# A two-block sequence model in fp32r on one core: remainders a tile behind, signal rows in pairs, the last projection in token halves

## The chip, the core and the metric

The kernel runs on one core of a Trainium2 chip. TensorE (PE) does the matmuls, VectorE (DVE), ScalarE (ACT) and GpSimd (POOL) the rest, SyncE (SP) issues most DMAs. The metric is the device time of one launch in microseconds (us), lower is better.

## The reference

Input `x` is 1024 tokens of 1024 channels, all float32. Two blocks follow each other.

```python
# block 1
h = rmsnorm(x, norm_mix)
z = short_conv(h @ w_in + b_in); x0, x1, v = split(z, 3)
s = v * x1
g = hyena_filter(...)            # three sin layers of width 64, decay, L1 norm
y = irfft(rfft(s) * rfft(g)) + s * skip
x = x + (y * x0) @ w_out + b_out
x = x + (silu(r @ w_gate) * (r @ w_up)) @ w_down     # r = rmsnorm(x), hidden 2816
x = rmsnorm(x, norm_final)
# block 2, conditioned on c, with a context of 256 tokens
hc = rmsnorm(ctx) * (1 + scale_c) + shift_c
hx = rmsnorm(x) * (1 + scale_x) + shift_x
q, k, v, low-rank decays, gates = hx @ w_in (and hc @ w_in for the context's states)
o = bidirectional chunked gated linear attention, 4 heads
merged = sig(gA) * ((norm(o) * silu(zA)) @ w_a) + sig(gB) * ((pool(u) * silu(zB)) @ w_b)
x = x + gate_x * (merged @ w_out)
out = rmsnorm(x, final_norm)
```

## The kernel before

Channels lie on the 128 partitions, tokens along the free dimension: an activation is 8 tiles (k-tiles) of [128, 1024]. A **panel** is 1024 x 128 weights, which give one output tile. Precision comes from splitting: weights into `whi` and `wlo`, activations into `H[:, 0]` and `H[:, 1]` (a rounded part and a remainder, "hi" and "lo"), and each k-tile of a panel is six matmuls of 512 columns (`panel_mm`, L1248). A panel comes by a DMA from SP into `wraw`, and POOL casts it (`whi`, L1191; L1179 for the first two) and subtracts (`wlo`, L1193; L1181), in two buffers: the split of panel n waits until panel n-2 is done (`panel_done`). Every engine runs its own hand-written list in order and they meet at semaphores; PSUM has four slots of [128, 1024], and job j uses slot j mod 4 after job j-4 was evacuated (`free`, `evac`).

The places that the change touches:
- **Start.** ACT makes the hi tile of each x tile (L1582) and its square (L1563), DVE the lo tile (L2005) and the running sum of squares (L1938), alternately per tile. PE runs panel `zin0` as the lo tiles come (L1248), sums over partitions (`norm_sums`, L1270), `zin1`, then spreads the reciprocal root over partitions (`norm_spread`, L1279), which ACT copies to `R1`. The signal rows (`z_tile`, L2034 and L2035, in buffer `zp`; `conv`, L2041 and L2043) need `R1`. Between them stand the three layers of the filter (`mlp`, L1287 on PE; `argument`, L1993 to L2001 on DVE; the sine on ACT), and from the second z panel group on the jobs of `ztap`: z panels, and filter taps (L1317).
- **wout** (`output`): panels 0 and 1 run interleaved over the k-tiles 5, 6 and 7, since the lo tiles (L2136) come one by one.
- **Last down panel group** (`down2`): DVE adds the output tile to X (L2262), waits for two squares of ACT (L1802, L1805), adds them to two sums (L1938 twice), waits for `gx_hi` (L1806), makes the lo tile `gx_lo` (L2268). PE then runs the low-rank panel over x (`lrx`), `norm_sums` of two sums, the rest of `lrx`, `norm_spread`, 16 small matmuls for a shift (L1519), and the same panel over the context (`lr`, HCH and HCL). ACT copies the spread to `ROTK` (`R3`, L1813); DVE and ACT make the second block's hi and lo tiles (L2287, L1817, L2292) and the low-rank rows `LRT`, on which the first matmuls of the heads wait (L512).
- **End** (`wout2`): eight panels of 1024 tokens; DVE evacuates into XN (L2393), ACT squares (L1753), DVE adds (L1938); then the sum (L1270), the reciprocal root (ACT L1568 and L1569 with a table load, DVE L1944 to L1947), the spread (L1279), eight tiles (L1968), and their stores on ACT's queue. Before it, DVE scales eight residual tiles by the first block's norm straight from PSUM (L2384).

## Time and profile before

| | |
|---|---|
| median of 3 runs | 2433.01 us (2432.05 to 2435.51) |
| profiled execution | 2434.14 us, span of the trace 2432.3 us |
| PE busy | 2364.2 us, 97% of the span, mean granted clock 0.987 |
| DVE, ACT, POOL busy | 1111.7, 610.6, 658.3 us |

PE is nearly always busy, so time is to be found where it isn't, and where its matmuls run at the lower of its two clock levels. Busy times of the other engines matter only where PE waits for them. A row of the timeline gives start, duration, engine, line, output<-inputs, count, and in brackets the idle time ahead of it with what ended that.

### The profile page before, as it was taken

The page shows a single profiled execution, that of the slowest core. Times are in us where ns is not written, and L with a number is a line of the kernel's source. Part 1 is how long each engine was busy: PE and PEld are TensorE (multiplying, and loading weights), DVE is VectorE, ACT ScalarE, POOL GpSimd, SP SyncE. Part 2 cuts the span into 40 slices and gives each one's busy share as a digit, 9 for nine tenths or more (in the row PEclk, how much of TensorE's full clock was granted, in tenths as well). Part 3 has the DMA queues.
Part 4 walks back from the last instruction along what each step waited for, and adds up shares of the span by engine and source line. Part 5 has one row for each costly group of instructions (what it writes and reads, how often), then busy time and mean ns, then how long its engine had stood idle before and what let it go on. Part 6 is the DMA issues. An engine that isn't in the chain of part 4 may idle for free.

```text
span 2432.3 us, 29258 instructions
## 1 busy us (share of the span) xinstructions
PE 2364.2 (97%) x11724; PEld 1905.9 (78%) x11724; DVE 1111.7 (46%) x1141; ACT 610.6 (25%) x679; POOL 658.3 (27%) x380
## 2 busy tenths in 40 slices
PE   7999999899999999999998999999999999999996
PEld 5666773478888888888887988888897877778885
DVE  6756445542762165313366826372732134400543
ACT  4333323512110001002133636362622011111101
POOL 2212210233333333323342212212222333322321
PEclk9999999999999999999998999999999999999998
DMA  4133239512221222112112102120215211112231
GB/s 156 51 122 123 82 138 353 206 44 78 95 91 47 87 78 103 44 42 78 43 61 112 43 26 64 36 69 26 78 34 190 98 66 57 57 44 78 89 118 69
DMA packets 77549, 211.66 MB, mean 87 GB/s; under 512 B 24214, under 2 KB 28120, under 8 KB 77210
## 3 DMA queue, kind: packets, MB, share of 16 engines
q1 hardware_dynamic: 64794, 172.72, 20.7%
q10 hardware_dynamic: 8288, 29.36, 3.2%
q0 software_dynamic: 4384, 8.40, 1.1%
q8 instruction: 61, 1.00, 0.2%
q14 instruction: 22, 0.18, 0.0%
HBM read 165.36 MB, written 40.37 MB: 85 GB/s over the span
## 4 chain that ended last, share of the span: by engine, by line
PE 75%; DVE 3%; ACT 1%; issue 1%; DVEq 0%; POOL 0%; ACTq 0%; POOLq 0%
PE ps L1248 63%; PE ps L555 5%; DVE T L1938 1%; PE ps L1543 1%; PE ps L602 1%; PE ps L623 1%; PE ps L584 1%; PE ps L621 1%; PE ps L622 1%; PE ps L1270 1%; DVE X L2262 0%; DVE XN L1968 0%; PE ps L1279 0%; PE ps L512 0%; ACT T L1802 0%
## 5 line engine op out<-in xcount | busy, mean ns | idle before, releaser
L1248 PE MATMUL ps<-H,whi 128*128 128x512 f32 x4000 | 1084.9, 393 | 13.0 <-DVE H L2005 10.0
L1248 PEld LDWEIGHTS ps<-H,whi 128*128 128x128 f32 x4000 | 752.3, 189 | 188.6 <-issue 25.2
L1248 PE MATMUL ps<-H,wlo 128*128 128x512 f32 x2000 | 618.8, 391 | 0.0
L1191 POOL CAST whi<-wraw 128x1024 fp32r<-128x1024 f32 x174 | 183.3, 1053 | 1565.7 <-PE ps L1248 831.6
L1193 POOL TENSOR_TENSOR wlo<-wraw,whi 128x1024 fp32r<-128x1024 f32 x178 | 452.2, 2541 | 47.0 <-ACT whi L698 33.1
L1248 PEld LDWEIGHTS ps<-H,wlo 128*128 128x128 f32 x2000 | 377.3, 189 | 79.3
L1248 PE MATMUL ps<-A,whi 128*128 128x512 f32 x1472 | 396.0, 391 | 7.5 <-DVE A L2322 4.9
L1248 PEld LDWEIGHTS ps<-A,whi 128*128 128x128 f32 x1472 | 277.4, 189 | 66.1 <-issue 5.3
L1248 PE MATMUL ps<-A,wlo 128*128 128x512 f32 x736 | 227.5, 390 | 0.0
L1248 PEld LDWEIGHTS ps<-A,wlo 128*128 128x128 f32 x736 | 138.8, 189 | 29.0
L2178 DVE TENSOR_TENSOR T<-ps,T 128x1024 f32<-128x1024 f32 x22 | 26.9, 1224 | 155.8 <-PE ps L1248 155.8
L2262 DVE TENSOR_TENSOR X<-ps,X 128x1024 f32 x24 | 29.3, 1223 | 143.1 <-PE ps L1248 142.7
L1767 ACT ACTIVATE A<-T 128x1024 f32 (+1 forms) x22 | 23.3, 1061 | 232.8 <-DVE T L2181 232.8
L2181 DVE TENSOR_TENSOR T<-T,T 128x1024 f32<-128x1024 f32 x22 | 73.6, 3345 | 2.5 <-ACT T L1764 1.4
L2198 DVE CUSTOM_DVE_ANT_0 T<-mw,crep 128x1024 f32<-128x1024 f32 x48 | 72.6, 1513 | 2.8 <-ACT crep L1781 0.7
L1938 DVE TENSOR_TENSOR T<-T,T 128x1024 f32<-128x1024 f32 x40 | 61.4, 1534 | 23.1 <-ACT T L1753 11.5
L555 PE MATMUL ps<-whi,H 128*128 128x256 f32 x512 | 64.4, 284 | 1.8 <-ACT whi L698 1.8
L555 PEld LDWEIGHTS ps<-whi,H 128*128 128x128 f32 x512 | 62.5, 192 | 2.6 <-issue 2.1
L2370 DVE TENSOR_TENSOR T<-X,ps 128x1024 f32<-128x1024 f32 x8 | 9.8, 1221 | 119.6 <-PE ps L1248 119.6
L1764 ACT ACTIVATE T<-T 128x1024 f32<-128x1024 f32 x22 | 23.3, 1061 | 158.8 <-DVE T L2176 158.8
L2034 DVE TENSOR_SCALAR zp<-cst,vec 128x2 f32<-128x2 f32 x24 | 8.7, 362 | 108.9 <-PE ps L1248 105.3
L925 DVE TENSOR_TENSOR T<-T,T 128x1024 f32<-128x1024 f32 x4 | 4.9, 1225 | 102.6 <-ACT T L753 102.6
(345 smaller groups left out, 2343.6 us busy)
## 6 DMA issues: line engine op xcount, KB each, us to landing
wraw<-in_panels SPq DMA_DIRECT2D x181, 512.0 KB, 3.5
mw<-in_modp SPq DMA_DIRECT2D x24, 512.0 KB, 3.5
g<-gsp SPq DMA_DIRECT2D x16, 512.0 KB, 3.7
gr<-g SPq DMA_DIRECT2D x16, 512.0 KB, 9.4
bs<-s SPq DMA_DIRECT2D x16, 512.0 KB, 9.5
YB<-yi POOLq DMA_DIRECT2D x14, 512.0 KB, 8.9
X<-in_xT SPq DMA_DIRECT2D x4, 1024.0 KB, 9.8
s<-sa SPq DMA_DIRECT2D x8, 512.0 KB, 2.6
```

Source lines behind the costliest of these rows:

```text
L555: last = mm(p(u)[:, t * DV:(t + 1) * DV], operand(act, a, k, (t0 + t) * P, P), w[:, :, k, :], start=(k == 0 and a == 0 and w is whi), stop ...
L584: last = mm(chunk(p(14 + dr), c), chunk(KD[dr], c), chunk(QD[dr], c), start=True, stop=True)
L602: last = mm(p(u)[:, (c % 4) * DV:(c % 4 + 1) * DV], KDT[dr][:, c, :], V[:, c, :], start=True, stop=True)
L621: mm(o, V[:, c, e * P:(e + 1) * P], chunk(SCO[0], c), start=True, stop=False)
L1191: nc.gpsimd.tensor_copy(whi[:, s, :, :], wraw[:, s, :, :]).then_inc(hi_made, 1)
L1193: nc.gpsimd.tensor_tensor(wlo[:, s, :, :], wraw[:, s, :, :], whi[:, s, :, :].bitcast(F32), ALU.subtract).then_inc(split_made, 1)
L1248: last = mm(p[:, c * step:(c + 1) * step], w[:, ws, k, :], operand(act, a, k, c * step, step), start=(q == 0 and w is whi and a == 0), sto ...
L1938: V_.tensor_tensor(acc, acc, tile, ALU.add).then_inc(n.acc, 1)
L2178: V_.tensor_tensor(TT[2][:, :], ps[us][:, :], TT[3][:, :], ALU.mult).then_inc(evac[us], 1)
L2181: V_.tensor_tensor(TT[2][:, :], TT[2][:, :], TT[0][:, :], ALU.mult).then_inc(ff_prod, 1)
L2198: i_ = V_.tensor_tensor_reduce(mprod[:, :], mw[f % 2][:, :], crep[:, w * D:(w + 1) * D], 1.0, 0.0, ALU.mult, ALU.add, macc[:, f % 8, w:w + 1])
L2262: V_.tensor_tensor(x, ps[slot(ph, u)][:, :], x, ALU.add).then_inc(evac[slot(ph, u)], 1)
```

## The change

1. **Start.** The constants `vec` are loaded before panel 0, and x tiles 0 and 1 by a DMA each (before: one for both). ACT makes all eight hi tiles first, then casts panel 1's `whi`, and DVE makes all eight lo tiles, then panel 1's `wlo`; POOL has only panel 0 there. Squares and sums come after. PE runs `zin1` ahead of the sums and splits `zin2` around the spread; the second filter layer's matmuls follow `zin2`, the third's the first z panel of `ztap`. ACT, not DVE, evacuates the filter layers with scale and bias (`filter_layer`, `fbf`). The first four signal rows go in pairs, with a second row buffer `zq`.
2. **wout**: panels 0 and 1 interleave in two parts, k-tiles 0 to 4 and 5 to 7.
3. **Last down group**: DVE makes the lo tile of the tile before between its addition to X and the sums of squares (`down_out`, `gx_low`), in a loop written out. PE runs the context's `lr` panel right behind the last down panel, then two k-tiles of `lrx`, the sums, six k-tiles.
4. **End**: the eight panels are run twice, each over 512 tokens (`CLOSING`), so eight panels are loaded and split again. The first half's sum stands behind panel 10 of 16, its spread behind panel 12, and its tiles and stores lie beside the rest. XN shares X's place, the residual tiles are loaded one by one by ACT while `mixb` runs, and DVE scales each beside its panel from a copy in TT[3]. Second-half stores go out on SP and ACT in turn.

```diff
-PHASES = [("mlp0", 1, 0), ("zin0", 1, 1), ("norm1", 1, 0), ("zin1", 1, 1), ("mlp1", 1, 0), ("zin2", 1, 1),
-          ("mlp2", 1, 0), ("zin3", 1, 1), ("ztap", len(ZTAP), len(ZPANELS)), ("sfwd", len(SFWD), X0_SFWD),
+PHASES = [("mlp0", 1, 0), ("zin0", 1, 1), ("zin1", 1, 1), ("norm1", 1, 0), ("zin2", 1, 1), ("mlp1", 1, 0),
+          ("zin3", 1, 1), ("mlp2", 1, 0), ("ztap", len(ZTAP), len(ZPANELS)), ("sfwd", len(SFWD), X0_SFWD),
...
-           ("pool", 24, 16), ("gb", 8, 8), ("mixb", 8, 8), ("normf", 1, 0), ("wout2", 8, 8), ("norm4", 1, 0)]
+           ("pool", 24, 16), ("gb", 8, 8), ("mixb", 8, 8), ("normf", 1, 0), ("woa", 8, 8), ("wob", 2, 2), ("norm4", 1, 0), ("woc", 6, 6), ("norm5", 1, 0)]
+CLOSING = [("woa", _u, 0, _u) for _u in range(8)] + [("wob", _u, 1, _u) for _u in range(2)]
+CLOSING += [("woc", _u, 1, 2 + _u) for _u in range(6)]
...
-        XN = at("XN", [P, KT, T], RA)
+        XN = X
...
 @block.sync
+            sp.dma_start(vec[:, :], d["vec"]).then_inc(vec_in, 16)
             panel(0, 0)
-            sp.dma_start(vec[:, :], d["vec"]).then_inc(vec_in, 16)
-            for k in range(4):
+            for k in range(2):
+                sp.dma_start(X[:, k, :], xv[:, k, :]).then_inc((cx_in, x_in[0])[k], 16)
+            for k in range(1, 4):
                 sp.dma_start(X[:, 2 * k:2 * k + 2, :], xv[:, 2 * k:2 * k + 2, :]).then_inc(x_in[k], 16)
...
+            for n in range(NSPLIT - KT, NSPLIT):
+                sp.wait_ge(split_made, n - 1)
+                panel(n, n % 2, n - KT)
+            for k in range(KT):
+                sp.wait_ge(n4.h, k + 1)
+                sp.dma_start(out[k * P:(k + 1) * P, 0:TH], XN[:, k, 0:TH]).then_inc(out_st, 16)
...
 @block.tensor
             project("zin0", 0, (n1.lo, 0))
             pe.wait_ge(const_in, 16)
+            project("zin1", 0)
             norm_sums("norm1", (TT[2], n1, KT + 2))
-            project("zin1", 0)
+            project("zin2", 0, part=range(KT - 4))
             norm_spread("norm1", n1, nr)
+            project("zin2", 0, part=range(KT - 4, KT))
             pe.wait_ge(filt_in, 208)
             mlp("mlp1", 0, fw2, fh, (sin_made, 1))
-            project("zin2", 0)
-            mlp("mlp2", 0, fw3, fh, (sin_made, 2))
             project("zin3", 0)
...
                     panel_mm(ps[slot("ztap", o)], j % 2, H, T, 8).then_inc(panel_done, 1)
+                    if o == 0:
+                        mlp("mlp2", 0, fw3, fh, (sin_made, 2))
...
-            for part in (range(KT - 3), range(KT - 3, KT - 2), range(KT - 2, KT - 1), range(KT - 1, KT)):
+            for part in (range(KT - 3), range(KT - 3, KT)):
                 for u in range(2):
                     output(u, part)
...
-            panel_mm(ps[slot("lrx", 0)], ws, H, T, 8, (gx_lo, gx0), part=range(KT - 3))
+            free("lr", 0)
+            pe.wait_ge(ncx.lo, KT)
+            panel_mm(ps[slot("lr", 0)], ws, HC, TC, 8).then_inc(lrc_done, 1)
+            panel_mm(ps[slot("lrx", 0)], ws, H, T, 8, (gx_lo, gx0), part=range(2))
             norm_sums("norm3s", (TT[3], n3, KT + 1), (TT[2], nf1, KT + 1))
-            panel_mm(ps[slot("lrx", 0)], ws, H, T, 8, (gx_lo, gx0), part=range(KT - 3, KT)).then_inc(aux_done, 1)
+            panel_mm(ps[slot("lrx", 0)], ws, H, T, 8, (gx_lo, gx0), part=range(2, KT)).then_inc(aux_done, 1)
...
-            last.then_inc(shift_made, 1)
-            free("lr", 0)
-            pe.wait_ge(ncx.lo, KT)
-            panel_mm(ps[slot("lr", 0)], ws, HC, TC, 8).then_inc(panel_done, 1)
+            last.then_inc(panel_done, 1)
...
+            closing(*CLOSING[0], range(KT - 1))
+            closing(*CLOSING[1], range(2))
+            closing(*CLOSING[0], range(KT - 1, KT))
+            closing(*CLOSING[1], range(2, KT))
+            for j in CLOSING[2:10]:
+                closing(*j)
+            half_sums("norm4", 0)
+            for j in CLOSING[10:12]:
+                closing(*j)
+            half_spread("norm4", 0)
+            for j in CLOSING[12:]:
+                closing(*j)
+            half_sums("norm5", 1)
+            half_spread("norm5", 1)
...
 @block.scalar
+            def filter_layer(l):
+                s = slot(f"mlp{l}", 0)
+                act.wait_ge(aux_done, A0[f"mlp{l}"] + 1)
+                act.wait_ge(arg_made, l)
+                A_(fa[:, :], ps[s][:, :], ACT.Identity, scale=vcol("f_freq"), bias=fbf[:, l:l + 1]).then_inc(evac[s], 1)
...
                 for u in range(2):
                     merged_hi(i * 2 + u, u)
+                    residual(i * 2 + u)
                     ma_load(i * 2 + u + 2, u)
...
+            act.wait_ge(nf1.rb, 1)
+            A_(TT[3][:, :], ps[slot("normf", 0)][:, :], ACT.Copy).then_inc(evac[slot("normf", 0)], 1)
...
 @block.vector
+            for i in range(2):
+                first_z(2 * i)
+                first_z(2 * i + 1)
+                for h in range(2):
+                    s_conv(2 * i + h, i, h, (zp, zq)[h])
+                if i == 0:
+                    argument_turns(1)
+                    argument_rest(1)
...
+                if last:
+                    for e in range(KT):
+                        down_out(e, e // 4, e % 4)
+                        if e:
+                            gx_low(e - 1)
+                        add_square(nf1, e, TT[2][:, :], TT[0][:, :], 1)
+                        add_square(n3, e, TT[3][:, :], TT[1][:, :], 1)
+                    gx_low(KT - 1)
...
+            def half_out(phase, u, h, e):
+                s, k, w = slot(phase, u), KT * h + e, slice(h * TH, (h + 1) * TH)
+                dve.wait_ge(panel_done, N0[phase] + u + 1)
+                V_.scalar_tensor_tensor(out=XN[:, e, w], in0=ps[s][:, 0:TH], scalar=mod[:, 16 + e, 0:1], in1=XN[:, e, w],
+                                        op0=ALU.mult, op1=ALU.add).then_inc(evac[s], 1)
+                dve.wait_ge(n4.sq, k + 1)
+                V_.tensor_tensor(TT[2][:, w], TT[2][:, w], TT[k % 2][:, 0:TH], ALU.add).then_inc(n4.acc, 1)
```

The new functions `closing`, `half_sums`, `half_spread`, `half_square`, `half_rsqrt`, `half_rstd` and `half_tile` do for 512 tokens what their whole forms did for 1024: 24 matmuls for a panel, 4 each for sum and spread.

DVE at the start, from its first memset on, before: the lo tile and the sum alternate.

```order
L2005 SCALAR_TENSOR_TENSOR H<-X,vec,H 128x1024 [waits dve_chain,hi_mix,vec_in]
L1938 TENSOR_TENSOR T_68<-T_68,T_66 128x1024 [waits sq_mix]
L2005 SCALAR_TENSOR_TENSOR H<-X,vec,H 128x1024 [waits hi_mix,acc_mix]
L1938 TENSOR_TENSOR T_68<-T_68,T_67 128x1024 [waits sq_mix]
L2005 SCALAR_TENSOR_TENSOR H<-X,vec,H 128x1024 [waits hi_mix,acc_mix]
```

DVE at the same place, after (behind five small operations on `vec`):

```order
L2116 SCALAR_TENSOR_TENSOR H<-X,vec,H 128x1024 [waits hi_mix,dve_chain]
L2116 SCALAR_TENSOR_TENSOR H<-X,vec,H 128x1024 [waits hi_mix] x7
L2134 TENSOR_TENSOR wlo<-wraw,whi 128x1024 [waits split_made,hi_made]
L2047 TENSOR_TENSOR T_68<-T_68,T_66 128x1024 [waits sq_mix]
L2047 TENSOR_TENSOR T_68<-T_68,T_67 128x1024 [waits sq_mix,acc_mix]
```

The lo tiles, on which PE waits, no longer wait for a sum; a weight subtraction came between.

PE behind the last down panel group, before: the shift's last matmuls, the context's panel (24 matmuls, three shown), then the heads.

```order
L1519 MATMUL ps<-mod,whi 128x1
L1519 MATMUL ps<-mod,wlo 128x1
L1248 MATMUL ps<-HCH,whi 128x256 [waits lo_ctx,evac3]
L1248 MATMUL ps<-HCL,whi 128x256
L1248 MATMUL ps<-HCH,wlo 128x256
```

PE after, from the last matmuls of `down2` (A):

```order
L1265 MATMUL ps<-A,wlo 128x512 x2
L1273 REGISTER_ALU
L1273 COMPARE_AND_BRANCH
L1265 MATMUL ps<-HCH,whi 128x256 [waits evac3,lo_ctx,evac1,split_made]
L1265 MATMUL ps<-HCL,whi 128x256
```

The 24 context matmuls stand ahead of `lrx`, the sums and the shift, and wait for DVE's evacuation of the last down tile (evac3); the matmuls on LRT follow the shift directly.

DVE at the very end, before:

```order
L2393 SCALAR_TENSOR_TENSOR XN<-ps,mod,XN 128x1024
L1938 TENSOR_TENSOR T_68<-T_68,T_67 128x1024 [waits sq_fin2]
L1939 REGISTER_ALU
L2388 REGISTER_ALU [waits acc_fin2]
L2388 COMPARE_AND_BRANCH
L1952 TENSOR_SCALAR nv<-ps 128x8 [waits aux_done]
```

DVE at the very end, after:

```order
L2526 SCALAR_TENSOR_TENSOR X<-ps,mod,X 128x512 [waits panel_done,acc_fin2]
L2529 TENSOR_TENSOR T_68<-T_68,T_67 128x512 [waits sq_fin2]
L2535 TENSOR_SCALAR nv<-ps 128x4 [waits aux_done,acc_fin2]
L2537 TENSOR_TENSOR nq<-nr 128x4 [waits r0_fin2]
L2538 TENSOR_TENSOR nq<-nq,nv 128x4 [waits dve_chain]
```

The last chain works on 512 columns and 4 sums in place of 1024 and 8.

## Rows read from the trace of the kernel before

**Rows 1.** Waits of PE: line, releaser, us in total, times, longest.

```profile
PE ps L1270 <- DVE T L1938: 10.3, 2, 6.0
PE ps L1248 <- DVE H L2005: 10.0, 5, 5.2
```

**Rows 2.** Timeline of the start, all engines.

```profile
9.40 1.28 ACT L1582 ACT_TABLE_LOAD   x1 [9.40 <-DMA X<-in_xT]
...
13.40 2.04 PE L1248 MATMUL ps<-H,whi 128*128 128x512 f32 x4 [5.24 <-DVE H L2005]
...
18.65 1.45 PE L1248 MATMUL ps<-H,whi 128*128 128x512 f32 x4
...
21.20 3.41 DVE L1938 TENSOR_TENSOR T<-T,T 128x1024 f32<-128x1024 f32 x1
...
34.84 1.39 PE L1270 MATMUL ps<-cst,T 128*128 128x1 f32 x12
```

**Rows 3.** X's tile view, first 40 us: issues (first and last start), their landing.

```profile
L965 SPq DMA_DIRECT2D X<-in_xT x4: 428/470/472, 2.5 to 4.0; - x4
...
DMA to landing us min/median/max: 6.8/9.8/12.8
```

**Rows 4.** Timeline from 37 to 104 us: filter layer, signal row, first taps.

```profile
40.00 3.74 DVE L1999 SCALAR_TENSOR_TENSOR fa<-fu,fa 128x1024 f32<-128x1024 f32 x3
...
51.30 1.21 DVE L2035 TENSOR_TENSOR zp<-ps,R 128x1024 f32<-128x1024 f32 x1
...
101.61 1.95 PE L1317 MATMUL ps<-wtap,hb 64*64 64x512 f32 x16
```

**Rows 5.** The chain that ended last: start, us, what (four panels, 192 matmuls).

```profile
1990.57 43.53 PE ps L1248 x192
```

**Rows 6.** Timeline at wout, POOL and PE.

```profile
498.81 1.04 POOL L1191 CAST whi<-wraw 128x1024 fp32r<-128x1024 f32 x1 [33.83 <-PE ps L1248]
...
502.32 1.21 PE L1248 MATMUL ps<-A,whi 128*128 128x512 f32 x4 [2.33 <-POOL wlo L1193]
```

**Rows 7.** Timeline around the end of `down2`.

```profile
1291.07 1.07 PE L1248 MATMUL ps<-H,whi 128*128 128x512 f32 x4
...
1293.23 4.03 DVE L1938 TENSOR_TENSOR T<-T,T 128x1024 f32<-128x1024 f32 x2 [1.44 <-ACT T L1802]
...
1298.73 1.22 DVE L2262 TENSOR_TENSOR X<-ps,X 128x1024 f32 x1
...
1304.01 6.96 PE L1270 MATMUL ps<-cst,T 128*128 128x1 f32 x32 [5.98 <-DVE T L1938]
...
1319.67 1.02 ACT L1813 ACTIVATE ROTK<-ps 128x1024 f32<-128x1024 f32 x1 [6.32 <-PE ps L1279]
...
1329.17 2.85 PE L512 MATMUL ps<-LRT,wup_h 16*128 16x512 f32 x8 [1.61 <-ACT LRT L1826]
```

**Rows 8.** The window behind it: busy us of PE, PEld, DVE, ACT, POOL; PEclk, DMA share, GB/s.

```profile
1329.20:1357.00 27.80, 27.80 (x112) 21.41 (x113) 27.52 (x28) 21.23 (x22) 7.14 (x3) 0.88 0.12 39
```

**Rows 9.** Timeline of the last 30 us.

```profile
2404.98 1.28 DVE L2393 SCALAR_TENSOR_TENSOR XN<-ps,mod,XN 128x1024 f32 x1 [6.94 <-PE ps L1248]
...
2409.06 3.54 PE L1270 MATMUL ps<-cst,T 128*128 128x1 f32 x16 [4.34 <-DVE T L1938]
...
2415.43 3.75 PE L1279 MATMUL ps<-cst,nr 128*128 128x128 f32 x16 [2.83 <-DVE nr L1947]
2419.22 9.62 DVE L1968 SCALAR_TENSOR_TENSOR XN<-XN,vec,ps 128x1024 f32<-128x1024 f32 x8 [3.85 <-PE ps L1279]
```

**Rows 10.** Groups by line and shape, DVE: busy, mean ns, idle before.

```profile
L920 DVE SCALAR_TENSOR_TENSOR SB<-SB,colb,SRB 128x256 f32<-128x256 f32 x28 | 13.5, 482 | 1.2 <-ACT SRB L741 1.2
...
L2384 DVE SCALAR_TENSOR_TENSOR XN<-XN,vec,ps 128x1024 f32<-128x1024 f32 x8 | 9.6, 1275 | 10.4 <-DMA XN<-xs 10.4
```

**Rows 11.** Groups by line, POOL, 2300 to 2400 us.

```profile
L1193 POOL TENSOR_TENSOR wlo<-wraw,whi 128x1024 fp32r<-128x1024 f32 x7 | 16.8, 2397 | 0.6
```

**Rows 12.** Page part 5: the costliest group with two SBUF inputs on DVE.

```profile
L2181 DVE TENSOR_TENSOR T<-T,T 128x1024 f32<-128x1024 f32 x22 | 73.6, 3345 | 2.5 <-ACT T L1764 1.4
```

More of the change, by code:

```diff
@@ L1550, in _, with closing, half_sums, half_spread @@
             norm_spread("normf", nf1, nr[:, 8:16])
-            panel_jobs("wout2", 2, H, ready=(m_lo, 0))
-            norm_sums("norm4", (TT[2], n4, KT + 2))
-            norm_spread("norm4", n4, nr)
+            def closing(phase, u, h, e, part=range(KT)):
+                n, p = N0[phase] + u, ps[slot(phase, u)]
+                if part[0] == 0:
+                    pe.wait_ge(split_made, n + 1)
+                    free(phase, u)
+                for k in part:
+                    if h == 0:
+                        pe.wait_ge(m_lo, k + 1)
+                    for w, a in ((whi, 0), (whi, 1), (wlo, 0)):
+                        last = mm(p[:, 0:TH], w[:, n % 2, k, :], H[:, a, k, h * TH:(h + 1) * TH],
+                                  start=(k == 0 and w is whi and a == 0), stop=(k == KT - 1 and w is wlo))
+                if part[-1] == KT - 1:
+                    last.then_inc(panel_done, 1)
+            def half_sums(phase, h):
+                free(phase, 0)
+                pe.wait_ge(n4.acc, KT * (h + 1) + 2)
+                for c in range(TH // P):
+                    last = mm(ps[slot(phase, 0)][:, c:c + 1], chunk(TT[2], h * TH // P + c), ones[:, 0:1],
+                              start=True, stop=True)
+                last.then_inc(aux_done, 1)
+            def half_spread(phase, h):
+                pe.wait_ge(n4.r, h + 1)
+                for c in range(TH // P):
+                    last = mm(chunk(ps[slot(phase, 0)], c), nr[:, 4 * h + c:4 * h + c + 1].to_broadcast([P, P]), ident,
+                              start=True, stop=True)
+                last.then_inc(n4.rb, 1)
+            closing(*CLOSING[0], range(KT - 1))
[12 more added lines that the diff above has]
+            half_spread("norm5", 1)
         @block.scalar
@@ L1613, in _ @@
             first_z("zin0", 0, 8)
+            first_z("zin1", 1, 16)
+            filter_layer(1)
             sine(1)
-            first_z("zin1", 1, 16)
-            act.wait_ge(arg_made, 3)
-            A_(hb[:, :, :].rearrange("p a b -> p (a b)"), fu[:, :], ACT.Sin).then_inc(hb_made, 1)
             first_z("zin2", 2, 9)
@@ L2402, in _constants @@
+            dve.wait_ge(evac[slot("norm4", 0)], turn("norm4", 0) + 1)
+            for k in range(KT):
+                half_tile(k, 0, TT[3])
+                if k % 3 == 2:
+                    half_out(*CLOSING[12 + k // 3])
+            for j in CLOSING[14:]:
+                half_out(*j)
+            half_rstd("norm5", 1)
+            dve.wait_ge(n4.rb, 2)
+            for k in range(KT):
+                half_tile(k, 1, ps[slot("norm5", 0)])
 def _constants():
```

232 lines of the change are left out of this document (146 added, 86 removed).

## The prediction

> **What bounds the kernel now.** I read the waits of PE first, then the timeline at each of them. PE is busy nearly throughout, so only stretches where PE waits, or where its matmuls run at half speed, can give anything. The largest waits are for sums of squares (10.3 us, of which one is 6.0) and for lo tiles at the start (10.0 us) [rows 1]. The timeline puts a place to each: the first 35 us, where one panel takes from 13.40 to 34.8 [rows 2], though a panel costs a quarter of 43.53 = 10.9 us when nothing is missing [rows 5]; wout, where PE waits 2.33 us for a weight split [rows 6]; the end of the last down group, where PE finishes near 1290.8, but DVE evacuates the last tile at 1298.73 and the sums start at 1304.01, after 5.98 us of nothing [rows 7]; and the last 27 us, one chain over all engines [rows 9]. A k-tile of a panel is 10.9 / 8 = 1.36 us. Both levels of PE's clock show in the sums: 12 small matmuls in 1.39 us at 34.84 (0.12 each) [rows 2], but 32 in 6.96 at 1304.01 (0.22 each) [rows 7] and 16 in 3.54 at the end [rows 9], both after a pause.
>
> The change touches these four places and nothing between, where PE is the bound. I cost each to a point at which both kernels have the same work behind them.
>
> **1. Start, up to the first taps (101.61 before [rows 4]).** X's four loads are issued 0.5 us apart and land 6.8 to 12.8 us later [rows 3]: 7.5 us for three intervals, 2.5 for a pair of tiles, 1.25 for one. The first pair landed at 9.40 [rows 2], so tile 0 alone lands at about 8.15. From landing to first matmul it took 4.0 us, with a table load of 1.28 in it [rows 2], which now comes with a small operation on `vec` before any tile is there. First matmul: 8.15 + 2.7 = 10.9, not 13.4. `vec` is now loaded ahead of panel 0, at most 0.5 us later for that panel, whose split ends a us and more before it is wanted. The first two k-tiles took 5.25 us (13.40 to 18.65 [rows 2], at the lower clock: four matmuls in 2.04 against 1.07 later [rows 7]); six more at 1.36 make 24.3. Does data hold it up? Tiles 6 and 7 land at 16.8, two hi and a lo tile later it is 20.4, and the last k-tile is due at 22.9: no. Before, DVE's sums stood between its lo tiles, one of them 3.41 us long beside a POOL subtraction [rows 2]; now neither is there. `zin1` follows to 35.2; its weights are ready at about 21.7 (ACT's cast, DVE's subtraction of 1.2 behind the lo tiles). The eight sums run beside `zin1`: 21.7 + 8 x 1.25, and 2.5 for collisions with POOL's next split, gives 34.2, a us before they are wanted. So the sums start at about the same time as before, but with a whole panel more behind PE.
>
> From there PE has the sums 1.9, `zin2` 10.9, spread and a filter layer about 1.9 each (taken like the taps' 1.95 [rows 4]) and `zin3` 10.9: 62.7. The next panel needs `zin2`'s slot, and that is DVE's chain: sums done 37.1, reciprocal root 2.9 (2.83 from sums to spread at the end [rows 9]), remainder of layer 0 at 3.74 [rows 4] and 0.7, sine and copy of R1 at 1.05 each (1.02 for such a copy [rows 7]): 46.6. Then two signal rows at 1.45 (1.21 and an edge [rows 4]), two convolutions of two operations at 1.25 (a third of 3.74 [rows 4]) and their product 1.25, layer 1 at 1.4 + 4.45 (an operation with one input is estimated at 0.7, a little over half of 1.25), the third row 1.45, and 1.5 for hand-overs and POOL: 64.7. So this new wait costs 2.0. Queued behind DVE there are only later rows; ACT has slack. Then a panel, a layer, a panel: 64.7 + 10.9 + 1.9 + 10.9 = 88.4. The third layer's sine is due then; its chain (evacuation, 1.4, 4.45, sine with table load) ends some 11 us after the panel ahead, inside the 12.8 that PE needs. Gain 101.6 - 88.4 = 13.2; I take 12.5 for small hand-overs left out. Bounds: 8 (lower clock lasting into `zin0`, or a longer DVE chain), 15 (no wait of PE on DVE).
>
> **2. wout.** Panel 0 ends two k-tiles, 2.7 us, earlier, so POOL's cast at 498.81 and the split behind it move up by that, more than the wait of 2.33 [rows 6]. The lo tiles 5 to 7 are made by then. Gain 2.3, bounds 1.5 and 2.4.
>
> **3. Last down group.** A DVE tile now has in a row: addition 1.22, lo tile 1.28 (which fills the 1.44 it waited for ACT), sums 2.5 to 4.03 [rows 7]: 5.0 to 6.6 us against the 8.2 of a PE panel (six k-tiles), so DVE, a tile late before, catches up and evacuates tile 7 at about 1291 to 1292.3. There is a new wait: the context panel needs that slot, 1.5 us. It takes 24 matmuls of half width, 2.7 at full clock, to 1295.0; two k-tiles of `lrx` to 1297.7, when the sums of squares are complete (1296.9); 32 sum matmuls at 0.12, 3.7 not 6.96 [rows 7]; six k-tiles 8.2, spread 1.9: ACT copies the spread at 1311.5, not at 1319.67 [rows 7]. The stretch from there to the heads' first matmul was 9.5 us [rows 7], set by DVE and ACT; the context panel used to fill PE's part of it and no longer does, so PE idles some 8 us. POOL's next split, which came behind that stretch, now falls into it: up to 1.5 more for DVE. Heads start at 1321 to 1322.5: gain 8.2 to 6.7, taken as 7. The lower end, 4, has 24 more heads matmuls at 0.11 over the full-clock price; the upper is 8.5.
>
> The heads' window ran at 0.88 of the full clock behind a pause of only 1.61 us [rows 8, 7], so it is slow already, and I add nothing for the longer pause. The Trainium skill (TensorE: Matmul & The Clock Gate, What's actually happening) says that a monitor sets PE's clock by how busy it has recently been, which speaks against taking work out of a pause. By that rule, with the window at 0.80, 27.8 x 0.88 / 0.80 costs 2.8 more: this gain would be 4.2 and the time 2404.
>
> **4. End.** Each of the 16 half panels costs PE 5.44, as 24 of the same matmuls: the sum doesn't change. Added inside it: four sum and four spread matmuls, 1.0. The split of a panel costs POOL 1.04 + 2.40 [rows 6, 11] per 5.44: covered, and if cover is gone each us over costs 16. The first half's reciprocal root and tiles lie beside panels 10 to 16. The eight residual loads move ahead on ACT's queue, between its casts in `mixb`, one per 10.9 us; the first-half stores stand on SP's queue behind the last panel load, where only other stores wait. The tail: before, 2404.98 to 2432.3 = 27.3. After: from evacuation to sums 4.08 [rows 9] less three half operations; DVE's go from 1.28 to 0.75 (between 0.48 at 256 columns [rows 10] and 1.28), so 2.6; sums a quarter of 3.54, 0.9; root as before 2.8; spread a quarter of 3.75, 0.95; eight tiles at 0.66 (half of 9.62 / 8, and some), 5.3; last store 3.3 (before 3.46 behind the last tile). 15.9. Gain 11.4 - 1.0 - 0.2 for the first panels = 10.2. Bounds 7 and 11.5.
>
> Scaling the residual moves from PSUM to a copy in SBUF. From PSUM it took 1.275 beside POOL's splits [rows 10, 11]; the kernel's own case with two SBUF inputs takes 3.345 beside them [rows 12]. Eight times 2.1 is 16.6 of DVE time, hidden since PE has four slots and DVE only 2.4 per half panel afterwards. The Trainium skill (SBUF — State Buffer, Who interferes with whom) has the rule: two SBUF inputs on DVE and a reading GpSimd instruction share a port pair under an exclusive lock. It adds that POOL is held up too. By it a split could reach 3.44 + 2.0 = 5.4 us, still inside 5.44 and the sum the same; a little more and PE waits, the third rival.
>
> **Sum.** 12.5 + 2.3 + 7 + 10.2 = 32.0. The profiled execution took 2434.1, 1.1 over the median of 2433.0; from the median: **2401**.
>
> **Rivals.** (a) The start is bound by DVE's filter and row chain: 8 us of wait before the next panel, not 2: +6, 2407. For it: two thirds of that chain is added up, not seen. Chance 0.14. (b) DVE doesn't catch up in the down group, since each tile's sums meet POOL's split (4.03 [rows 7]) in step with PE; the context panel then waits for the late tile itself: +6, 2407; 0.10. (c) Splits collide at the end, 0.25 over in each of 16: +4, 2405; 0.10. (d) PE's clock stays low through `zin0`: 8 x 2.62 for 13.4, +7.5, 2408.5; against it stands 18.65, where it rose while PE still paused between tiles; 0.08. (e) Slower than before: the second loading starves the end. A load waits for a split, a split for a panel. Were the two buffers to work in series, a split of 3.44 and its load (at most the 6.8 of the quickest MB [rows 3], for half a MB) could take 8 us per half panel, 2.6 over 5.44: 16 x 2.6 = 41, 2442. It turns slower than before from 7.5 on. Against it: loads are issued a panel ahead; 0.03.
>
> **How the numbers follow.** My forecast has 0.55, the rivals 0.45. From 2393 (a us or two beyond the four upper bounds, 37 in all) to 2410 (the four lower bounds make 2412, but they don't fall together) holds over 0.8, with (a) to (d) inside. About 5 us (0.2%) is what a measurement can tell from nothing: only (e) is slower, 0.03; 0.01 lies within; 0.96 is faster.
>
> **What would show it.** First matmul near 10.9, `zin0` done near 24, first taps near 88. No wait of PE on `wlo` at wout. Heads' first matmul about 7 us closer to the last down panel, with a pause of PE before it. Sixteen half panels in 88 us without waits, and 16 us from the last matmul to the end. Wrong would be a POOL wait in the end stage, a tail over 18, or first taps after 94.

## The result, and the profile after

The changed kernel takes 2418.07 us (median of 4 runs, 2417.81 to 2420.39), the kernel before 2434.15 beside it (2432.05 to 2435.51). The ratio is 0.9936, with a 95% interval of 0.9923 to 0.9949: about 16 us faster, where 32 were forecast, and outside the range of 2393 to 2410. The profiled execution after took 2420.39 us (span 2418.6), 13.75 less than that of before; the account below is made between these two.

The same instruction in both traces shows where the time went. Each line counts what was gained since the line above it.

| up to | before | after | gained | forecast |
|---|---|---|---|---|
| first taps on PE | 101.61 | 97.12 | 4.5 | 12.5 |
| last matmuls on `YB`, ahead of wout | 477.10 | 472.09 | 0.5 | 0 |
| sums behind wout | 578.66 | 571.02 | 2.6 | 2.3 |
| PE's first matmuls of `down2` that wait for DVE's last `A` tile | 1232.46 | 1224.83 | 0.0 | 0 |
| heads' first matmul | 1329.17 | 1322.88 | -1.3 | 7 |
| first matmul of `mixa` | 1850.29 | 1845.10 | -1.1 | 0 |
| spread ahead of the last projection | 2315.70 | 2310.62 | -0.1 | 0 |
| end of the span | 2432.3 | 2418.6 | 8.6 | 10.2 |

So two places did what was forecast, the start did a third of it, and the place behind the last down panel lost 2.4 where 7 were to be gained. The waits of PE after (line, releaser, us in total, times, longest) name the two places that failed:

```profile
PE ps L1265 <- DVE X L2384: 7.1, 1, 7.1
PE ps L1265 <- DVE zp L2150: 7.0, 1, 7.0
PE ps L517 <- ACT LRT L1909: 6.1, 1, 6.1
...
PE ps L1265 <- DVE H L2116: 4.2, 1, 4.2
PE ps L1600 <- DVE nr L2540: 2.9, 1, 2.9
PE ps L1593 <- DVE T L2529: 2.4, 1, 2.4
```

The waits of [rows 1] are smaller or gone (10.0 for lo tiles is 4.2, the sums' 6.0 is not in the list). But of the first three two are new and the third has grown: the context's panel waits for the last tile's addition to X, the first `ztap` panel for a signal row, and the heads for `LRT`, 1.6 before and 6.1 now.

**Start**, timeline (start, us, engine, line, in brackets the idle time ahead):

```profile
12.29 2.04 PE L1265 MATMUL ps<-H,whi 128*128 128x512 f32 x4 [4.17 <-DVE H L2116]
...
38.83 2.35 DVE L2105 TENSOR_SCALAR fu<-fa 128x1024 f32<-128x1024 f32 x1
...
51.67 1.04 POOL L1208 CAST whi<-wraw 128x1024 fp32r<-128x1024 f32 x1 [11.04 <-PE ps L1265]
52.02 1.77 DVE L2156 SCALAR_TENSOR_TENSOR ca<-zp,vec,ca 128x1024 f32<-128x1024 f32 x1
...
52.79 3.25 POOL L1210 TENSOR_TENSOR wlo<-wraw,whi 128x1024 fp32r<-128x1024 f32 x1
...
53.83 3.31 DVE L2158 SCALAR_TENSOR_TENSOR ca<-zp,vec,ca 128x1024 f32<-128x1024 f32 x1
...
65.98 3.20 POOL L1210 TENSOR_TENSOR wlo<-wraw,whi 128x1024 fp32r<-128x1024 f32 x1
...
67.02 2.71 DVE L2112 TENSOR_SCALAR fu<-fa 128x1024 f32<-128x1024 f32 x1
...
71.14 2.05 PE L1265 MATMUL ps<-H,whi 128*128 128x512 f32 x4 [6.99 <-DVE zp L2150]
...
97.12 1.95 PE L1339 MATMUL ps<-wtap,hb 64*64 64x512 f32 x16
```

An operation of the convolution that takes 1.28 alone takes 3.31 beside POOL's subtraction, a clamp of 0.69 takes 2.71, and PE waits 6.99 us for the row behind them. The panel after that wait starts at the lower clock: four matmuls in 2.05, not 1.07.

**Behind the last down panel**, timeline:

```profile
1283.93 5.24 DVE L2047 TENSOR_TENSOR T<-T,T 128x1024 f32<-128x1024 f32 x2
...
1284.89 3.20 POOL L1210 TENSOR_TENSOR wlo<-wraw,whi 128x1024 fp32r<-128x1024 f32 x1
...
1289.20 1.22 DVE L2384 TENSOR_TENSOR X<-ps,X 128x1024 f32<-128x1024 f32 x1
...
1290.67 0.55 PE L1265 MATMUL ps<-HCH,whi 128*128 128x256 f32 x1 [7.07 <-DVE X L2384]
...
1298.02 3.83 PE L1287 MATMUL ps<-cst,T 128*128 128x1 f32 x32
1301.71 2.05 PE L1265 MATMUL ps<-H,whi 128*128 128x512 f32 x4
...
1311.38 1.95 PE L1296 MATMUL ps<-cst,nr 128*128 128x128 f32 x16
...
1313.37 1.02 ACT L1896 ACTIVATE ROTK<-ps 128x1024 f32<-128x1024 f32 x1 [9.13 <-PE ps L1296]
...
1322.88 3.79 PE L517 MATMUL ps<-LRT,wup_h 16*128 16x512 f32 x8 [6.08 <-ACT LRT L1909]
```

PE is done with `down2` at 1283.60. DVE is at the sums of the tile before, which take 5.24 beside POOL's subtraction (2.49 without it), and only then adds the last tile. These rows stand against [rows 7]. The window behind the heads' start (busy us of five engines, PEclk, DMA share, GB/s) answers [rows 8]:

```profile
1322.90:1350.70 27.80, 27.80 (x105) 20.92 (x106) 27.53 (x31) 21.25 (x21) 4.19 (x3) 0.84 0.12 38
```

0.84 where it was 0.88 costs 27.8 x 0.04 / 0.84 = 1.3 us, the 1.1 that the table shows behind the heads' start.

**End**, timeline; the first row is a half sum of DVE beside a split, the next two are the first half's sums and spread, the others answer [rows 9]:

```profile
2332.07 2.43 DVE L2529 TENSOR_TENSOR T<-T,T 128x512 f32<-128x512 f32 x1 [0.70 <-ACT T L2012]
...
2367.68 0.95 PE L1593 MATMUL ps<-cst,T 128*128 128x1 f32 x8
...
2379.51 1.05 PE L1600 MATMUL ps<-cst,nr 128*128 128x128 f32 x8
...
2402.47 0.75 DVE L2526 SCALAR_TENSOR_TENSOR X<-ps,mod,X 128x512 f32<-128x512 f32 x1 [2.94 <-PE ps L1584]
...
2404.75 1.02 PE L1593 MATMUL ps<-cst,T 128*128 128x1 f32 x8 [2.40 <-DVE T L2529]
...
2408.66 2.08 PE L1600 MATMUL ps<-cst,nr 128*128 128x128 f32 x8 [2.88 <-DVE nr L2540]
2410.77 5.36 DVE L2544 SCALAR_TENSOR_TENSOR X<-X,vec,ps 128x512 f32<-128x512 f32 x8 [2.17 <-PE ps L1600]
```

From the last evacuation to the end it is 16.1 us (27.3 before).

### The profile page after: what moved, and what is told of

It is laid out like the page before. It is cut to its first block, busy times and chain, and to the rows that moved or that the text cites. A ratio compares the mean times of both kernels' runs of the same rounds, so it can differ in the third digit from the quotient of the medians.

```text
span 2418.6 us, 29288 instructions
## 1 busy us (share of the span) xinstructions
PE 2358.0 (97%) x11724; PEld 1900.8 (79%) x11724; DVE 1150.4 (48%) x1168; ACT 625.7 (26%) x700; POOL 693.6 (29%) x394
## 3 DMA queue, kind: packets, MB, share of 16 engines
q8 instruction: 63, 1.03, 0.2%
## 4 chain that ended last, share of the span: by engine, by line
PE 76%; DVE 3%; ACT 1%; issue 0%; POOL 0%; ACTq 0%; DVEq 0%; POOLq 0%
PE ps L1265 60%; PE ps L560 5%; PE ps L1584 3%; DVE T L2047 1%; PE ps L1566 1%; PE ps L607 1%; PE ps L628 1%; PE ps L627 1%; PE ps L589 1%; PE ps L626 1%; DVE X L2384 0%; PE ps L517 0%; PE ps L545 0%; ACT T L1885 0%; PE ps L642 0%
## 5 line engine op out<-in xcount | busy, mean ns | idle before, releaser
L1265 PEld LDWEIGHTS ps<-H,whi 128*128 128x128 f32 x3744 | 704.1, 189 | 174.5 <-issue 29.8
L1208 POOL CAST whi<-wraw 128x1024 fp32r<-128x1024 f32 x182 | 197.5, 1085 | 1551.5 <-PE ps L1265 788.2
L1265 PE MATMUL ps<-H,wlo 128*128 128x512 f32 x1872 | 578.9, 391 | 0.0
L1210 POOL TENSOR_TENSOR wlo<-wraw,whi 128x1024 fp32r<-128x1024 f32 x186 | 478.3, 2572 | 48.3 <-ACT whi L703 33.7
L1265 PEld LDWEIGHTS ps<-H,wlo 128*128 128x128 f32 x1872 | 353.3, 189 | 74.5
L2384 DVE TENSOR_TENSOR X<-ps,X 128x1024 f32 (+1 forms) x24 | 29.4, 1225 | 143.1 <-PE ps L1265 142.7
L2305 DVE TENSOR_TENSOR T<-T,T 128x1024 f32<-128x1024 f32 x22 | 73.6, 3347 | 2.5 <-ACT T L1847 1.4
L2047 DVE TENSOR_TENSOR T<-T,T 128x1024 f32<-128x1024 f32 x32 | 58.9, 1840 | 2.3 <-ACT T L1885 1.5
```

Source lines behind the costliest of these rows:

```text
L1208: nc.gpsimd.tensor_copy(whi[:, s, :, :], wraw[:, s, :, :]).then_inc(hi_made, 1)
L1210: nc.gpsimd.tensor_tensor(wlo[:, s, :, :], wraw[:, s, :, :], whi[:, s, :, :].bitcast(F32), ALU.subtract).then_inc(split_made, 1)
L1265: last = mm(p[:, c * step:(c + 1) * step], w[:, ws, k, :], operand(act, a, k, c * step, step), start=(q == 0 and w is whi and a == 0), sto ...
L2047: V_.tensor_tensor(acc, acc, tile, ALU.add).then_inc(n.acc, 1)
L2305: V_.tensor_tensor(TT[2][:, :], TT[2][:, :], TT[0][:, :], ALU.mult).then_inc(ff_prod, 1)
L2384: V_.tensor_tensor(x, ps[slot(ph, u)][:, :], x, ALU.add).then_inc(evac[slot(ph, u)], 1)
```

## The experiments

All are edits of the changed kernel; each ratio is to the kernel before. Since the transfers between 360 and 460 us move a total by several us from run to run, I also compare by stage. For the start I take the first and the eighth taps on PE (97.12 and 209.82 in the changed kernel, 214.31 for the eighth before). For the place behind `down2` I take the distance from the matmuls that wait for DVE's last `A` tile to the heads and to `mixa`. With the same code there, five kernels gave 620.3 to 622.3 us to `mixa`, so 2 us of that is scatter. The start scatters as much: in the five kernels that have the changed kernel's start, the first taps stand at 95.24 to 97.51 and the eighth at 207.94 to 210.21. So the 4.5 of the table above stands for 4.1 to 6.4, against the one trace of before.

| kernel | us (median) | ratio, 95% | to heads | to `mixa` |
|---|---|---|---|---|
| before | 2434.15 | 1 | 96.7 | 617.8 |
| changed | 2418.07 | 0.9936 (0.9923 to 0.9949) | 98.1 | 620.3 |
| ctx_back | 2412.98 | 0.9907 (0.9890 to 0.9923) | 94.7 | 615.8 |
| lrx_first | 2411.66 | 0.9905 (0.9888 to 0.9921) | 91.7 | 613.2 |
| split_behind | 2414.84 | 0.9918 (0.9902 to 0.9935) | 93.9 | 616.4 |
| back_split | 2408.37 | 0.9888 (0.9871 to 0.9904) | 90.1 | 609.8 |

### Behind the last down panel

**ctx_back**: PE's order of before, DVE's new order kept; the context's panel (the last line) stands behind the shift.

```diff
...
-            panel_mm(ps[slot("lr", 0)], ws, HC, TC, 8).then_inc(lrc_done, 1)
-            panel_mm(ps[slot("lrx", 0)], ws, H, T, 8, (gx_lo, gx0), part=range(2))
+            panel_mm(ps[slot("lrx", 0)], ws, H, T, 8, (gx_lo, gx0), part=range(KT - 3))
             norm_sums("norm3s", (TT[3], n3, KT + 1), (TT[2], nf1, KT + 1))
...
+            panel_mm(ps[slot("lr", 0)], ws, HC, TC, 8).then_inc(panel_done, 1)
...
```

> The changed kernel with PE's order of before behind the last down panel (five k-tiles over x, sums, three k-tiles, spread, shift, then the context's panel), and DVE's new order kept. Theory (it is the context panel's new place that cost the time, the lo tiles a step later gain a little): sums start near 1294.5, PE pauses 4 us ahead of them, heads start near 1318, 5 us less than the changed kernel, 2413, and about 2.5 to 4 less at this place than in the kernel before. Rival (the new place is neutral and DVE's late last tile is all there is): within 1 us of 2418. Second rival (the place gains, as the prediction had it): slower, 2420 or more.

```profile
1299.78 6.96 PE L1287 MATMUL ps<-cst,T 128*128 128x1 f32 x32 [4.08 <-DVE T L2047]
1324.83 2.99 PE L517 MATMUL ps<-LRT,wup_h 16*128 16x512 f32 x8 [1.61 <-ACT LRT L1909]
```

PE's sums wait 4.08, as expected, and run at the lower clock (6.96, where the changed kernel's take 3.83). The heads start 3.4 earlier than in the changed kernel, counted from the same matmuls, `mixa` 4.4. (Here the profiled execution lost 5 us at the transfers before 460 us; the stage shows it well all the same.) So the context panel's new place costs about 4 us, and the theory held in that. The other half of it, that the lo tiles a step later gain 2.5 to 4 at this place against before, isn't shown: the 2.0 that the table has are no more than the scatter.

**lrx_first**: seven k-tiles over x, the context's panel, the sums, the last k-tile.

```diff
+            panel_mm(ps[slot("lrx", 0)], ws, H, T, 8, (gx_lo, gx0), part=range(KT - 1))
...
             panel_mm(ps[slot("lr", 0)], ws, HC, TC, 8).then_inc(lrc_done, 1)
-            panel_mm(ps[slot("lrx", 0)], ws, H, T, 8, (gx_lo, gx0), part=range(2))
             norm_sums("norm3s", (TT[3], n3, KT + 1), (TT[2], nf1, KT + 1))
-            panel_mm(ps[slot("lrx", 0)], ws, H, T, 8, (gx_lo, gx0), part=range(2, KT)).then_inc(aux_done, 1)
+            panel_mm(ps[slot("lrx", 0)], ws, H, T, 8, (gx_lo, gx0), part=range(KT - 1, KT)).then_inc(aux_done, 1)
```

> The changed kernel with another order on PE behind the last down panel: seven k-tiles of the low-rank panel over x, the context's panel, the sums, the last k-tile, the spread. Theory (the change put work that is ready behind work that is not: the context's panel waits for the last tile's evacuation, and six k-tiles stand between the sums and the spread): PE's 7.1 us wait goes, ROTK is copied near 1305 instead of 1313.4, the heads start near 1314.5 instead of 1322.9; 8 us less, 2410. Rival (the heads wait for a chain on DVE and ACT that doesn't hang on the spread's place): heads start after 1321, within 1 us of 2418.

```profile
1302.50 3.75 PE L1296 MATMUL ps<-cst,nr 128*128 128x128 f32 x16 [1.03 <-DVE nr L2056]
...
1315.80 3.79 PE L517 MATMUL ps<-LRT,wup_h 16*128 16x512 f32 x8 [5.98 <-ACT LRT L1909]
```

PE no longer waits for the last tile; ROTK is copied at 1306.29 and the heads start at 1315.80, 6.3 earlier by the stage, and `mixa` 7.0. The theory held, a little short: PE waited 1.03 for the root, and the spread behind that wait took 3.75 at the lower clock.

**split_behind**: POOL's splits held until DVE's sums of the tile before are made.

```diff
                     pool.wait_ge(panel_done, i * 2 + s - 1)
+                    if sums is not None and sums + s > 3:
+                        pool.wait_ge(n3.acc, sums + s)
...
+            for i in range(d2 // 2 + 1, d2 // 2 + 5):
+                pair(i, sums=2 * i - d2 - 1)
...
```

> The changed kernel in which POOL splits the last panels of down2 and the two behind only after DVE's sums of squares of the tile before (from the fourth tile on). Theory (DVE stays late because its sums of 5.3 us fall on POOL's split in every tile, and take 2.5 without it): DVE catches up within two tiles, evacuates the last tile within 2 us of PE's end (1283.6), PE's wait ahead of the context's panel falls from 7.1 to about 1.5 us, that panel runs at full clock, heads start near 1315.5; 7 us less, 2411. Rival (the sums are long for another reason, so DVE stays late): sums still near 5 us, evacuation near 1290, no change or slower where PE now waits for splits.

```profile
1269.49 4.55 DVE L2053 TENSOR_TENSOR T<-T,T 128x1024 f32<-128x1024 f32 x2
...
1282.66 1.23 DVE L2390 TENSOR_TENSOR X<-ps,X 128x1024 f32<-128x1024 f32 x1 [1.35 <-PE ps L1271]
...
1284.14 0.36 PE L1271 MATMUL ps<-HCH,whi 128*128 128x256 f32 x1 [1.96 <-DVE X L2390]
...
1294.82 1.68 PE L1271 MATMUL ps<-H,whi 128*128 128x512 f32 x4
```

Here DVE waits for PE ahead of the last tile, so it has caught up, and PE's wait falls to 1.96: what kept DVE late was the overlap of its work with the splits. The edit made that overlap shorter and did not end it: the sums of three tiles still took 4.55 to 4.67, not the 2.5 of the theory (5.26 in the changed kernel), and a tile 7.2 (7.9 there). So DVE was level with PE only at the seventh tile, not within two, helped by a wait of PE of 0.74 for a split that came late. And the heads come only 4.2 us earlier, not 7: the context's panel still took from 1284.14 to 1288.58 (4.4, not 2.7), and the six k-tiles behind the sums 9.9, not 8.2, again starting at the lower clock.

**back_split**: both edits.

> ctx_back and split_behind together: PE's order of before behind the last down panel, and POOL's splits held behind DVE's sums. Theory (two causes, each worth its own: DVE's late last tile, and PE's work put in the wrong places): DVE is on time, so the sums find their data ready at 1289.5 behind five k-tiles, run at full clock (3.6 us, 7.0 in ctx_back), the spread follows three k-tiles later, ROTK near 1299 against 1313.4 and 1306.7, heads start near 1309.5; 11 to 13 us less than the changed kernel, 2406. Rival (one cause seen twice, the pause of PE): no better than the better of the two, 2411 to 2413.

```profile
1291.52 5.30 PE L1293 MATMUL ps<-cst,T 128*128 128x1 f32 x32 [0.52 <-DVE T L2053]
...
1314.42 1.99 PE L517 MATMUL ps<-LRT,wup_h 16*128 16x512 f32 x8 [0.47 <-ACT LRT L1915]
```

PE hardly pauses now (0.52 and 0.47). Heads 8.0 earlier than in the changed kernel, `mixa` 10.5: more than either edit alone, so there were two causes. best, best2 and best3 (below) have this edit too and repeat it: 609.1 to 609.8 us to `mixa`. Still the heads start 5 us later than expected (1314.42, for 1309.5): the sums began at 1291.52, not 1289.5, and took 5.30, not 3.6, and the three k-tiles behind them took 5.8, where 4.1 is the full clock.

### Start

**rows_first**: the third row ahead of the second layer's argument on DVE.

```diff
-                first_z(2 * i)
+                if i == 0:
+                    first_z(0)
                 first_z(2 * i + 1)
                 for h in range(2):
                     s_conv(2 * i + h, i, h, (zp, zq)[h])
+                    if i == 0 and h == 0:
+                        first_z(2)
```

> The changed kernel with one move on DVE: the third signal row (zin2's) is evacuated right behind the first row's convolution, ahead of the second filter layer's argument. Theory (PE's 7.0 us wait ahead of the first ztap panel is the place of that row in DVE's list, behind about 8.7 us of argument): that wait is gone, the panel behind it takes 10.9 us, not 13.2, and the first taps stand near 90, not at 97.1, since the last layer's sine now comes about 2 us late; about 7 us less, 2411. Rival (DVE has too much work here in any order, its operations lengthened beside POOL's splits): the wait only moves to the next place where PE needs the filter, first taps no earlier than 95, at most 2 us less, 2416.

```profile
86.32 6.48 DVE L2110 SCALAR_TENSOR_TENSOR fa<-fu,fa 128x1024 f32<-128x1024 f32 x3
...
93.56 1.06 ACT L1726 ACTIVATE hb<-fu 128x1024 f32<-128x1024 f32 x1 [1.82 <-DVE fu L2112]
...
94.77 3.52 PE L1339 MATMUL ps<-wtap,hb 64*64 64x512 f32 x16 [7.54 <-ACT hb L1726]
```

2419.67 us, 0.9935 (0.9919 to 0.9952): nothing gained. The wait of 7 us went from 71 to 94.77, where the third layer's argument (6.48 beside a split, 3.74 alone) is late. The rival held.

**rows_arg**: also the first `ztap` row and the third layer's argument ahead of the fourth row's convolution on DVE, and the taps' sine ahead of the next row on ACT.

```diff
...
+                    if i == 1 and h == 0:
+                        z4 = ztap_job("panel", 4)
+                        z_tile(ps[slot("ztap", z4)], evac[slot("ztap", z4)], turn("ztap", z4) + 1, 4, 10)
+                        argument_turns(2)
+                        argument_rest(2)
...
```

> As rows_first, and on DVE the third filter layer's argument goes ahead of the fourth row's convolution and the product, with the first ztap panel's row just ahead of it; on ACT the taps' sine goes ahead of that row's middle tap. Theory (the time lies in DVE's order, not in its amount of work: rows_first only moved the wait from 70 to 87 us because two convolutions and a product, 8 us long, stood ahead of the argument): PE has no wait of over 1 us from its first matmul to the taps, which start near 87.5 (94.8 in rows_first, 97.1 in the changed kernel); 8 to 9 us less than the changed kernel, 2410, if the rows put off don't bring a wait later. Rival (DVE is full from 48 us on in any order): the wait for the sine stays over 4 us, or comes back ahead of the third ztap panel; 2415 or more.

```profile
102.01 4.52 DVE L2203 TENSOR_TENSOR gacc<-tabs,gacc 128x1024 f32<-128x1024 f32 x2
106.57 0.23 DVE L2149 TENSOR_SCALAR zp<-cst,vec 128x2 f32<-128x2 f32 x1
106.70 1.22 DVE L2150 TENSOR_TENSOR zp<-ps,R 128x1024 f32<-128x1024 f32 x1
...
107.98 1.09 PE L1351 MATMUL ps<-tap,cst 64*128 64x512 f32 x1 [4.49 <-DVE zp L2150]
```

The first taps start at 86.64, 10.5 us earlier and 2 better than the prediction had them, with no wait of PE between its first matmul and them (best, with the same start, has 87.92). But at 104 a new one of 4.49 comes, for a row behind two sums of 4.52. At the eighth taps (205.77; 207.64 in best) 4.0 of the 10.5 are left; 2416.35 us, 0.9925 (0.9908 to 0.9941). Theory and rival each held in part.

**taps_later** and **taps_once**: the taps' sums a panel later, in taps_later (the first two added lines) for all panels and ahead of the next products, in taps_once (the last two) for the first pair only and behind them.

```diff
+                for m in tap_values_of(n - 1):
+                    tap_added(m)
                 for m in tap_values_of(n):
                     tap_made(m)
...
+                for m in tap_values_of(n - 1) if n == 6 else ():
+                    tap_added(m)
...
```

> As rows_arg, and DVE adds each pair of taps to the L1 sum one panel later, behind the next panel's row. Theory (what rows_arg lost again, a 4.5 us wait of PE near 104 for the row of the third ztap panel, stands behind two sums of 4.5 us in DVE's list, so it is order again): that wait is under 1 us and the matmuls behind it run at full clock; 5 to 6 us less than rows_arg and 9 to 10 less than the changed kernel, 2408 to 2410. Rival (DVE is full there, by its amount of work): the wait moves on to a later panel and the time stays within 2 us of rows_arg's 2416.

Timeline of POOL, DVE and PE in taps_later:

```profile
101.25 3.21 POOL L1210 TENSOR_TENSOR wlo<-wraw,whi 128x1024 fp32r<-128x1024 f32 x1
...
102.29 2.20 DVE L2149 TENSOR_SCALAR zp<-cst,vec 128x2 f32<-128x2 f32 x1
...
122.13 4.55 DVE L2203 TENSOR_TENSOR gacc<-tabs,gacc 128x1024 f32<-128x1024 f32 x2
...
128.09 1.16 PE L1265 MATMUL ps<-H,whi 128*128 128x512 f32 x4 [1.87 <-DVE tap L2198]
```

2430.87 us, 0.9990 (0.9981 to 0.9999): nearly all of the change's gain lost. The sum put off stood in each later panel ahead of the products for which PE's next panel waits; five waits of 1.87 and a period that went from 16.6 to 18.5 and 20 us put the eighth taps at 216.53. Neither theory nor rival had this: the edit itself was wrong.

> As rows_arg, but only the first pair of taps is added later, behind the next pair's products; the other pairs stay where the changed kernel has them. Theory (taps_later was slower because in every later panel the sum then stood ahead of the products for which PE's next panel waits, 1.9 us and a longer period each time, while the first one alone is what delays the row): taps at 87, PE's wait near 104 falls from 4.5 to about 2 us, the period of 16.6 us from the third taps on is kept, and the eighth taps start near 202 (205.8 in rows_arg, 209.8 in the changed kernel); 7 to 8 us less than the changed kernel, 2410 to 2411. Rival (any sum put off costs what it gives): no better than rows_arg, 2416.

2412.43 us, 0.9910 (0.9894 to 0.9927). The wait near 104 is 1.91, the period stays 16.6, and the eighth taps start at 201.28, 8.5 before the changed kernel. That is the theory's 202 in this trace; but best3, with the same start, has them at 205.12, and with the scatter of the changed start the gain lies anywhere from 2.8 to 8.9.

### Together

**best** is rows_arg and back_split, **best2** has taps_later in rows_arg's place, **best3** has taps_once.

> rows_arg and back_split together. Theory (the two stages don't share work, so gains add): 8.5 and 12 us less than the changed kernel, 2398. Rival (a pause taken out at one place comes back at the next transfer-bound place, the waits for the spectrum's loads between 360 and 460 us): the gain of the start is lost in part there, 2402 to 2407.

> best with the taps' sums a panel later too. Theory (gains of the two stages add): 10 us from the start and 10.5 behind down2, 2398 to 2400. Rival (the start's gain is lost at the transfers between 360 and 460 us): 2404 to 2406 as best.

> taps_once and back_split together. Theory (the gains of the two stages add): 8 from the start and 10.5 behind down2, 2400. Rival (the start's gain is lost at the transfers between 360 and 460 us): 2404 to 2406 as best.

best: 2406.38 us, 0.9887 (0.9870 to 0.9903); best2: 2420.51, 0.9947 (0.9933 to 0.9960); best3: 2403.46, 0.9871 (0.9855 to 0.9888). best2 carries the mistake of taps_later. best3 is the fastest of all, 14.6 us under the changed kernel by the medians and 15.8 by the two ratios. The gains of the two stages do add (5.6 for taps_once and 9.7 for back_split by the medians), though both stay under what I had expected. In the profiled executions the start's gain isn't lost at the transfers: at the eighth taps taps_once, best and best3 are 8.5, 2.2 and 4.7 us ahead of the changed kernel, at the last matmul on `YB`, behind the transfers, 8.6, 2.5 and 4.3. What differs is the start itself, from one execution to the next. It was not tried to have both lrx_first and split_behind in one kernel. Nor was it tried what the start would be with POOL's splits held away from DVE, as split_behind does it behind `down2`.

## Why the prediction was wrong, point by point

Two steps of the working failed. At the start it was the 1.5 us allowed for hand-overs and POOL in DVE's chain: operations lengthened beside POOL's splits made that chain 5.2 us longer, and PE waited 7.0 us, not 2.0. Behind the last down panel it was "DVE catches up": at the last tile DVE was still 5.6 us behind PE, with sums of 5.3 us, not 2.5 to 4.03, and PE waited 7.07 us, not 1.5. Behind both waits PE's clock was low, which the sum left out. At the end a smaller term was mis-sized, 1.0 for 2.0.

**Start: 4.5, not 12.5.** The order on PE was right and the price of DVE's chain was not. Against the working (first taps at 88.4) three terms were off, and they make up the 8.7: the first tile landed at 9.09, not 8.15, and its lo tile took 1.79 beside POOL's split of panel 0, so the first matmul stood at 12.29, not 10.9 (1.4); PE's wait for the row was 7.0, not 2.0 (5.0); and the panel behind that wait took 13.24 (71.14 to 84.38), since it began at the lower clock (2.3). This is rival (a), with the clock added to it. The 5.0 can be read off DVE's rows: 2.0 more for a convolution (3.31), 0.5 for another (1.77), 0.7 for the three operations of the argument (4.46), 2.0 for the clamp (2.71), together 5.2 against an allowance of 1.5 for hand-overs and POOL. R1 came 1.1 late as well: the reciprocal root took 4.1, not 2.9, since an operation of the first layer's argument (2.35, beside the subtraction that ended at 40.63) stood in the middle of it on DVE. rows_first showed that the chain as a whole, not the place of one row, was the bound of the order as made; rows_arg and taps_once showed that another order of the same operations gives 8.5 to 10.7 at the first taps (the five kernels that have it) and, in taps_once, 8.5 at the eighth (4.7 in best3). That POOL is what made the chain long is read from these rows; no run held it back here.

**wout: 2.6, forecast 2.3.** Right, a little over the upper bound of 2.4; PE's wait on `wlo` is gone.

**Last down group: 1.3 lost at the heads, 7 forecast.** The step that failed first is "DVE catches up". I had priced a DVE tile at 5.0 to 6.6 us and it took 7.9: an addition 1.22, a lo tile 1.28, two sums 5.3. The upper price of the sums came from [rows 7], 4.03, where they began 2.0 us after PE's end of the next panel and met only the later part of the split that follows this end. With DVE 1.9 us less late (5.6 behind PE at the last tile, 7.5 before) they begin 0.3 us after that end (1283.93 and 1283.60), and lie on the split whole, in six tiles running; with a tile of 7.9 against PE's 8.16 DVE gains 0.26 a tile and hardly gets out of it. That is rival (b), to which I gave 0.10 although coming earlier is what brings the sums onto the split; split_behind, which had DVE level with PE by shortening that overlap, showed that this is the cause. The second is the clock: the context's panel behind the pause took 4.6, not 2.7, and the six k-tiles behind 32 one-column matmuls 9.7, not 8.2. Together 5.6 + 1.9 + 1.5 = 9.0, which covers the 8.3 that are missing. With DVE on time the change's order was still 4 us worse than the old one with DVE on time, 90.1 against 93.9 to the heads: the panel that used to fill PE's time behind the spread now stood ahead of it.

Behind the heads' start another 1.1 us went: their window ran at 0.84 behind a wait of 6.08, at 0.88 before behind one of 1.61 (0.80 was assumed for the longer one), and at 0.94 in back_split, where the wait is 0.47. The Trainium skill (TensorE: Matmul & The Clock Gate, What's actually happening) has PE's clock set by how busy PE has recently been. The trace agrees with it, and I had left it out of the sum.

**End: 8.6, forecast 10.2.** The mechanism was right: 16 half panels with one wait of 0.5 us, and a tail of 16.1 against 15.9 (in it the spread took 2.08, not 0.95, at the lower clock, and the last store 2.4, not 3.3). The mis-sized term is what was added inside, 1.0: the first half's sums and spread are four calls each but 8 matmuls each in the trace, and took 0.95 + 1.05 = 2.0. Half of 16 could have been read from the counts in [rows 9], and the working itself has 0.9 and 0.95 for the same work in the tail. Rival (c) fell: the residual tiles took 1.29 (median of eight, the longest 1.94), not 3.3, and splits, 1.13 + 2.53 in the mean, fitted into 5.44. That was in part luck: what met the subtraction instead were the half sums, 2.43 to 2.68 for 0.69, and with the residual tile a half panel cost DVE 5.24 of PE's 5.44. Rival (e) fell with it. Rival (d) fell as well: the clock was low for two k-tiles of `zin0`, as in the sum. Of the signs of being wrong two came, first taps after 94 (97.12) and a wait for POOL in the end stage (the 0.5, once).

Above the single terms, the error was to treat start and last down group as independent: both rested on DVE being quick enough in a stretch where it is nearly full, and they failed in the same way. The lower bounds, 8 and 4, held a longer chain of DVE or a lower clock, and neither held a collision in every tile; and the range left out the case in which both bounds fall together.

## What to carry to other kernels

Where an engine is to catch up, price its operations at the length that they have beside the work which will lie on them after the change, not where they lie now; where both engines go round with nearly one period, a collision can come back in every round, as it did here in six tiles running. Ahead of a wait that stays, put work that is ready; and count the lower clock behind a new pause in the same sum as the pause. Moving one item in a full queue moves the wait, so look at who is late next before the edit is worth anything.
